# An eight-core attention layer: K, V and Q of the next head made in units between the key tiles of the current head

## The chip, the cores and the metric

The kernel runs on the eight cores of one Trainium2 chip, all with the same program on other data: each core has one of two batch entries and a quarter of its 8192 positions. The metric is the device time of the slowest core, in microseconds. No core waits for another.

## The reference

One layer of a bidirectional encoder: a hybrid mixer (a gated linear recurrence beside latent attention), cross-attention into a memory of 256 tokens, and a ConvFFN. The change touches the latent attention alone:

```python
q = (c_q @ w_uq).reshape(B_, S_, MLA_HEADS, QK_HEAD)          # 8 heads of 96 = 64 + 32 rotary
kv = (c_kv @ w_ukv).reshape(B_, S_, MLA_HEADS, QK_NOPE + V_DIM)
k = jnp.concatenate([k_nope, k_rope_h], axis=-1)
q = rms_norm(q, q_norm)
k = rms_norm(k, k_norm)                                       # then rotary on the last 32
s = jnp.einsum('bhqd,bhkd->bhqk', q_blk, kh).astype(jnp.float32) * scale
p = jax.nn.softmax(s, axis=-1)
return jnp.einsum('bhqk,bhkd->bhqd', p.astype(vh.dtype), vh)  # per block of 128 queries
```

A core makes K and V for all 8192 keys of its batch entry from the latent CKVN, and Q for its own 2048 queries and two halo positions.

## The kernel before

Every instruction is recorded by `op(engine, fn, reads, writes)` in program order; each engine runs its own list in that order and waits on the counters of the other engines for what it reads and writes. So the order in which Python calls `op` is the order in which each engine works, and an instruction that waits holds back all behind it on its engine.

The stages follow each other with barriers: input projection and recurrence (to about 1740 us), attention over heads (to about 3725 us), output projection, cross-attention, FFN. The change lies in the attention stage.

There are eight PSUM banks. `PS()` hands out banks 0 to 4 in turn, to scores and to everything else; bank 5 is `SSK`, the sums of squares of K; `PSACC()` hands out 6 and 7, the accumulators of the outputs. `SCRB()` hands out eight SBUF scratch buffers in turn. K, V, Q and 1/norm of K (`KT`, `VV`, `QT`, `RK`) have two buffers each, by the head's parity.

`kgen(h)` (L970) runs over 16 blocks of 512 keys. For each: one matmul for K (L976), Square on ScalarE (L981), scaling into `KT` on VectorE (L983), and eight one-column matmuls (L991, L993) that read Square's result and sum it over features. At its end VectorE, then Ln and Exp on ScalarE turn the sums into `rk` (L997 to L1000). `vgen(h)` (L1002) has per block four matmuls (L1012) and a cast (L1016). The queries are made at the head of `do_head(h)` (L1020) in five blocks of 410: two matmuls for q (L1033), two for its rotated partner (L1040), Square (L1047), a matmul with ones, Ln and Exp (`fm_rstd`, L413, L418, L421), and five operations on VectorE (L1050 to L1064).

Then the sweep: for each of five query blocks over 64 key tiles of 128, with the scores two tiles ahead (`LOOK`). `qk(t)` is the score matmul (L1075), `expv(t)` the exponential on ScalarE with `rk` as its scale (L1083), and the value matmul into the accumulator (L1085), whose 65th row sums the weights. After tile 63 VectorE takes the reciprocal of that row (L1099). The rest of the block, `fin` (L1102), is kept pending and issued when the next block is at t = `DEFER` = 8: a matmul that spreads the reciprocal over 64 rows (L1104), a copy of the accumulator on ScalarE that waits for the reciprocal (L1107), and the product on VectorE (L1109). The last `fin` of a head follows its last block at once.

The order over heads is: K and V of head 0; then for each head h the K and V of head h+1, the Q of head h, the sweep of head h.

Of the kernel before, what the change touches and what calls it, by code (L numbers as in the profile page):

```python
# [14 lines left out]
EPS = 1e-6  # L15
# [204 lines left out]
def _build(CH, dbg, stop, holder):  # L220
# [37 lines left out]
    with ExitStack() as st:  # L258
# [711 lines left out]
        def kgen(h):  # L970
            kt = KT[h % 2]
            rk = RK[h % 2]
            for kb in range(NKB):
                c0 = kb * 512
                pk = PS()
                op("pe", lambda e, pk=pk, c0=c0: e.matmul(pk.ap[0:64, :], lhsT=WUKV.ap[:, h * 128:h * 128 + 64],  # L976
                                                      rhs=CKVN.ap[:, c0:c0 + 512], start=True, stop=True),
# [3 lines left out]
                op("act", lambda e, sq_ap=sq_ap, pk=pk: e.activation(out=sq_ap[0:64, 0:512], in_=pk.ap[0:64, :], func=AF.Square),  # L981
                   reads=[pk], writes=[sq])
                op("dve", lambda e, pk=pk, c0=c0: e.tensor_scalar(out=kt.ap[0:64, c0:c0 + 512], in0=pk.ap[0:64, :],  # L983
                                                                 scalar1=ppc("gk", 0, slice(0, 64)), scalar2=None, op0=ALU.mult),
                   reads=[pk, PP, sq], writes=[kt])

                def mms(e, sq_ap=sq_ap, kb=kb, c0=c0):
                    ins = None
                    for i in range(4):
# [7 lines left out]
            op("dve", lambda e: e.tensor_scalar(out=rk.ap[:, 0:NKT], in0=SSK.ap[:, 0:NKT], scalar1=1.0, scalar2=96.0 * EPS,  # L997
                                                op0=ALU.mult, op1=ALU.add), reads=[SSK], writes=[rk])
            op("act", lambda e: e.activation(out=rk.ap[:, 0:NKT], in_=rk.ap[:, 0:NKT], func=AF.Ln), reads=[rk], writes=[rk])
            op("act", lambda e: e.activation(out=rk.ap[:, 0:NKT], in_=rk.ap[:, 0:NKT], func=AF.Exp, scale=-0.5), reads=[rk], writes=[rk])  # L1000

        def vgen(h):  # L1002
            vv = VV[h % len(VV)]
            vv3 = VV3[h % len(VV)]
            for kb in range(NKB):
# [3 lines left out]
                def mmv(e, pv=pv, c0=c0):  # L1009
# [6 lines left out]
                op("dve", lambda e, pv=pv, kb=kb: e.tensor_copy(out=vv3[:, kb * 4:(kb + 1) * 4, 0:64],  # L1016
                                                             in_=pv.ap[:, 0:256].rearrange("p (t c) -> p t c", c=64)),
                   reads=[pv], writes=[vv])

        def do_head(h):  # L1020
            kt = KT[h % 2]
            rk = RK[h % 2]
            vv = VV[h % len(VV)]
            vv3 = VV3[h % len(VV)]
            qt = QT[h % 2]
            for (q0, n) in qblocks:
# [3 lines left out]
                def mmq(e, pq=pq, q0=q0, n=n):  # L1030
# [6 lines left out]
                def mmr(e, pr=pr, q0=q0, n=n):  # L1037
# [9 lines left out]
                op("act", lambda e, sq_ap=sq_ap, pq=pq, n=n: e.activation(out=sq_ap[0:96, 0:n], in_=pq.ap[0:96, 0:n], func=AF.Square),  # L1047
                   reads=[pq], writes=[sq])
                rb = fm_rstd([(sq, sq_ap[0:96, 0:n], 96, 0)], 96, n, 96.0, SCRB)
                op("dve", lambda e, pq=pq, rb=rb, q0=q0, n=n: e.scalar_tensor_tensor(  # L1050
# [471 lines left out]
```

How the kernel before makes its waits and increments, by code:

```python
                def body(engobj, ops=ops, e=e):  # L106
                    for waits, fn, tok in ops:
                        for k, v in waits:
                            engobj.wait_ge(sems[k], v)
                        if fn is None:
                            continue
                        ins = fn(engobj)
                        if tok[0] == e:
                            ins.then_inc(sems[e], 1)
                        else:
                            ins.then_inc(sems[tok[0]], 16)
```

## Time and profile before

| | |
|---|---|
| median of the runs | 5251.71 us (2 runs, 5232.23 and 5271.19) |
| the profiled execution | 5231.66 us, span of its slowest core 5229.8 us |
| spans of the eight cores | 5215.1 to 5229.8 us, granted clock 0.735 to 0.738 |
| TensorE matmul / weight load busy | 3121.9 us (60%) / 1137.0 us (22%) |
| ScalarE busy | 2648.2 us (51%) |
| VectorE busy | 2100.4 us (40%) |
| GpSimd busy | 113.9 us (2%) |

Busy shares are averages over stages with different limits; the attention stage has to be read from its own stretches. A matmul's duration holds its way through the array, so matmuls overlap and a busy TensorE isn't TensorE at its peak. The granted clock is given as a share of 2.4 GHz: 0.50 is 1.2 GHz. Times in the timeline count from the start of the span.

### The profile page before, as it was taken

How to read it: one execution, taken by the hardware profiler on the slowest of the kernel's cores; microseconds unless marked ns; L12 is line 12 of the kernel's file. 1: busy time of each engine (PE TensorE's matmuls, PEld its weight loads, DVE VectorE, ACT ScalarE, POOL GpSimd, SP SyncE). 2: the span in 40 equal slices, each digit the busy share in tenths (PEclk: the TensorE clock that was granted, in tenths of full speed). 3: DMA queues.
4: the chain of work that ended last, by engine and by line, in shares of the span. 5: the costliest groups of instructions: out<-in, count | busy, mean ns of one | idle time of the engine just before them, and what ended most of it. 6: DMA issues, size and time to landing. Idle time of an engine off the chain costs nothing.

```text
span 5229.8 us, 55749 instructions; the slowest of 8 cores (5215.1 to 5229.8 us)
## 1 busy us (share of the span) xinstructions
PE 3121.9 (60%) x12941; PEld 1137.0 (22%) x13008; DVE 2100.4 (40%) x3299; ACT 2648.2 (51%) x4734; POOL 113.9 (2%) x194
## 2 busy tenths in 40 slices
PE   2333333343321487879797979788577444577776
PEld 1111111111110222222222222222122111233332
DVE  1555555555445422130312130311201333588888
ACT  1544445454445286859595959588500222233333
POOL 1000000000000000000000000000000000000000
PEclk6666656666655587979796979799755555799999
DMA  4011100100100000000000000000021000211111
GB/s 99 25 27 33 36 30 23 33 17 20 33 24 0 8 1 1 1 1 1 1 1 1 1 1 1 1 1 1 1 81 24 0 0 0 37 25 25 25 25 65
DMA packets 54851, 95.46 MB, mean 18 GB/s; under 512 B 8308, under 2 KB 32404, under 8 KB 54552
## 3 DMA queue, kind: packets, MB, share of 16 engines
q1 hardware_dynamic: 18152, 63.40, 3.8%
q0 software_dynamic: 36400, 28.51, 3.8%
q8 instruction: 135, 2.21, 0.2%
q14 instruction: 164, 1.34, 0.1%
HBM read 112.02 MB, written 8.39 MB: 23 GB/s over the span
## 4 chain that ended last, share of the span: by engine, by line
PE 42%; DVE 21%; ACT 18%; issue 14%; DMA 3%; POOL 1%; DVEq 1%; ACTq 1%; POOLq 0%; SPq 0%
PE ps L1085 13%; PE ps L1075 7%; ACT arena L1083 4%; DVE arena L659 3%; PE ps L642 3%; DVE arena L1354 3%; DVE arena L387 3%; PE ps L1377 2%; PE ps L1179 2%; ACT arena L1349 2%; PE ps L396 2%; DVE arena L1381 2%; ACT arena L981 1%; PE ps L976 1%; PE ps L991 1%
## 5 line engine op out<-in xcount | busy, mean ns | idle before, releaser
L1083 ACT ACTIVATE arena<-ps,arena 128x410 bf16<-128x410 f32 x2560 | 1313.2, 599 | 92.8 <-PE ps L1075 80.3
L1085 PE MATMUL ps<-arena 128*65 128x410 bf16 x2560 | 863.7, 337 | 72.5 <-ACT arena L1083 27.9
L1075 PE MATMUL ps<-arena 96*128 96x410 bf16 x2560 | 864.3, 343 | 40.4 <-DVE arena L1064 40.4
L1099 DVE RECIPROCAL arena<-ps 1x410 f32<-1x410 f32 x40 | 108.7, 2718 | 1198.9 <-PE ps L1085 1198.9
L1085 PEld LDWEIGHTS ps<-arena 128*65 128x65 bf16 x2560 | 276.7, 108 | 1004.7 <-issue 1004.5
L396 PE MATMUL ps<-arena 128*128 128x128 bf16 (+1 forms) x944 | 116.7, 301 | 603.7 <-DVE arena L387 603.7
L381 ACT ACTIVATE arena<-arena 128x1024 bf16<-128x1024 f32 (+2 forms) x118 | 124.5, 1055 | 573.0 <-issue 221.7
L1342 PE MATMUL ps<-arena 128*128 128x412 bf16 (+1 forms) x1760 | 320.3, 339 | 75.4 <-DVE arena L1354 54.3
L670 PE MATMUL ps<-arena 128*128 128x512 bf16 (+1 forms) x88 | 47.4, 539 | 487.9 <-DVE arena L664 423.2
L1354 DVE SCALAR_TENSOR_TENSOR arena<-ps,arena 128x410 f32<-128x410 f32 (+1 forms) x440 | 272.9, 641 | 46.1 <-ACT arena L1349 22.5
L1377 PE MATMUL ps<-arena 128*128 128x512 bf16 x682 | 205.5, 414 | 140.2 <-DVE arena L1365 97.9
L1349 ACT ACTIVATE arena<-ps,arena 128x410 f32<-128x410 f32 (+1 forms) x220 | 139.7, 679 | 290.1 <-PE ps L1342 290.1
L659 DVE SCALAR_TENSOR_TENSOR arena<-arena 128x512 f32<-128x512 f32 (+1 forms) x264 | 184.8, 700 | 207.4 <-ACT arena L655 187.4
L1075 PEld LDWEIGHTS ps<-arena 96*128 96x128 bf16 x2560 | 247.1, 97 | 73.2 <-issue 64.4
L413 PE MATMUL ps<-arena 128*128 128x512 bf16 (+4 forms) x152 | 67.1, 514 | 315.9 <-ACT arena L868 73.2
L1381 DVE TENSOR_TENSOR arena<-arena,ps 128x512 f32<-128x512 f32 x352 | 228.9, 685 | 51.9 <-PE ps L1377 45.7
L396 PEld LDWEIGHTS ps<-arena 128*128 128x128 bf16 (+1 forms) x944 | 89.3, 136 | 648.0 <-issue 648.0
L1342 PEld LDWEIGHTS ps<-arena 128*128 128x128 bf16 x1760 | 168.0, 98 | 228.2 <-issue 105.1
L981 ACT ACTIVATE arena<-ps 64x512 bf16<-64x512 f32 x128 | 75.5, 590 | 248.3 <-PE ps L976 248.3
L387 DVE SCALAR_TENSOR_TENSOR arena<-arena 128x1024 bf16<-128x1024 f32 (+2 forms) x118 | 151.5, 1284 | 99.0 <-POOL arena L385 94.7
L983 DVE TENSOR_SCALAR arena<-ps,arena 64x512 bf16<-64x512 f32 x128 | 95.1, 743 | 215.4 <-ACT arena L981 215.3
L991 PE MATMUL ps<-arena 64*128 64x1 bf16 x512 | 90.7, 177 | 148.5 <-ACT arena L981 148.5
(193 smaller groups left out, 3931.5 us busy)
## 6 DMA issues: line engine op xcount, KB each, us to landing
arena<-xs SPq DMA_DIRECT2D x96, 512.0 KB, 22.2
arena<-w_up POOLq DMA_DIRECT2D x22, 512.0 KB, 5.7
out<-arena SPq DMA_DIRECT2D x16, 512.0 KB, 2.7
arena<-w_down POOLq DMA_DIRECT2D x11, 512.0 KB, 5.1
arena<-w_in POOLq DMA_DIRECT2D x8, 360.0 KB, 4.4
arena<-gvec SPq DMA_DIRECT2D x4, 512.0 KB, 6.9
arena<-w_mem_kv POOLq DMA_DIRECT2D x1, 2048.0 KB, 21.2
arena<-w_out POOLq DMA_DIRECT2D x2, 1024.0 KB, 24.5
```

The lines of the kernel that those rows point to most:

```text
L387: op("dve", lambda e: e.scalar_tensor_tensor(out=hb.ap[0:n], in0=x_ap, scalar=rs, in1=gb.ap[0:n], op0=ALU.mult, op1=ALU.mult), reads=[xbuf ...
L396: ins = e.transpose(pbf[:, kc * 128:kc * 128 + n], hb.ap[0:n, kc * 128:(kc + 1) * 128], IDENT.ap[0:n, 0:n])
L642: ins = e.matmul(pb.ap[:, 0:n], lhsT=WIN3[:, kc, ct * 128:(ct + 1) * 128], rhs=HT3[:, kc, 0:n], start=(kc == 0), stop=(kc == 7))
L659: op("dve", lambda e, xc=xc, ct=ct, cwo=cwo, tp=tp: e.scalar_tensor_tensor(out=xc.ap[:, 0:n], in0=XR3[:, ct, tp:tp + n], scalar=PP.ap[:, c ...
L1075: op("pe", lambda e, pb=pb, t=t: e.matmul(pb.ap[:, 0:n], lhsT=kt.ap[0:96, t * 128:(t + 1) * 128], rhs=qt.ap[0:96, q0:q0 + n], start=True, ...
L1083: op("act", lambda e, pb=pb, pt_=pt_, t=t: e.activation(out=pt_.ap[:, 0:n], in_=pb.ap[:, 0:n], func=AF.Exp, scale=rk.ap[:, t:t + 1]), read ...
L1085: op("pe", lambda e, pt_=pt_, t=t: e.matmul(po.ap[0:65, 0:n], lhsT=vv3[:, t, :], rhs=pt_.ap[:, 0:n], start=(t == 0), stop=(t == NKT - 1)), ...
L1342: ins = e.matmul(pg.ap[:, 0:n + 2], lhsT=wu4[:, kc, s, jj * 128:(jj + 1) * 128], rhs=HNT3[:, kc, t0:t0 + n + 2], start=(kc == 0), stop=(kc ...
L1349: op("act", lambda e, c_=c_, pg=pg, wsrc=wsrc, wb=wb, bsrc=bsrc, bb=bb, n=n: e.activation(out=c_.ap[:, 0:n], in_=pg.ap[:, 1:n + 1], func=A ...
L1354: op("dve", lambda e, c_=c_, pg=pg, wsrc=wsrc, wb=wb, tp=tp, n=n: e.scalar_tensor_tensor(out=c_.ap[:, 0:n], in0=pg.ap[:, tp:tp + n], scala ...
L1377: ins = e.matmul(pb.ap[:, :], lhsT=at3[:, jj, o0:o0 + 128], rhs=wd3[:, jj, half * 512:(half + 1) * 512], start=(jj == 0), stop=(jj == GP - 1))
L1381: op("dve", lambda e, pb=pb, xt=xt, half=half: e.tensor_tensor(out=xt.ap[:, half * 512:(half + 1) * 512], in0=xt.ap[:, half * 512:(half + ...
```

## The change

The generation of K, V and Q is cut into units: 16 for K and one for its end, 16 for V, 5 for Q, 38 a head. Those of head 0 run ahead of the sweeps, one after the other. Those of head h+1 are handed to `do_head(h)` as a list `bg`, and one is issued after the value matmul of tile t-2 at t = 10, 17, 24, 31, 38, 45, 52 and 59 of each query block: eight a block, 40 places for 38 units, in the order K, K's end, V, Q. So blocks 1 and 2 of a head get the K units, block 3 K's end and seven of V, block 4 eight of V, block 5 the last of V and the five of Q. What is left over would follow the head.

The banks are divided: scores take 0 to 2 in turn (`PSQ`), units and `fin` 3 and 4, Q units 3 to 5. `DEFER` goes from 8 to 4. The instructions of a unit are those of the old loop bodies, with the same operands.

```diff
--- before.py
+++ after.py
+        ps_pool = [[0, 1, 2, 3, 4]]
         def PS():
-            b = psum[psi[0] % 5]
+            pool = ps_pool[0]
+            b = psum[pool[psi[0] % len(pool)]]
             psi[0] += 1
             return b
+        psq = [0]
+        def PSQ():
+            b = psum[psq[0] % 3]
+            psq[0] += 1
+            return b
+        def with_pool(pool, fn):
+            if pool is None:
+                return fn()
+            old_ = ps_pool[0]
+            ps_pool[0] = pool
+            try:
+                return fn()
+            finally:
+                ps_pool[0] = old_
...
-        def kgen(h):
+        def kgen_units(h):
...
-            for kb in range(NKB):
+            def unit(kb):
...
+            def final():
...
+            for kb in range(NKB):
+                units.append((lambda kb=kb: unit(kb), [3, 4]))
+            units.append((final, [3, 4]))
+            return units
-        def vgen(h):
+        def vgen_units(h):
...
+            return [(lambda kb=kb: unit(kb), [3, 4]) for kb in range(NKB)]
-        def do_head(h):
+        def qgen_units(h):
...
+            return [(lambda q0=q0, n=n: unit(q0, n), [3, 4, 5]) for (q0, n) in qblocks]
+        def gen_units(h):
+            return kgen_units(h) + vgen_units(h) + qgen_units(h)
+        def do_head(h, bg):
...
                 def qk(t, q0=q0, n=n):
-                    pb = PS()
+                    pb = PSQ()
...
                 LOOK = 2
-                DEFER = 8
+                DEFER = 4
                 for t in range(NKT + LOOK):
...
                     if t == DEFER and fin_pending:
-                        fin_pending.pop(0)()
+                        with_pool([3, 4], fin_pending.pop(0))
+                    if t >= 10 and (t - 10) % 7 == 0 and bg:
+                        u, pool = bg.pop(0)
+                        with_pool(pool, u)
...
             while fin_pending:
-                fin_pending.pop(0)()
+                with_pool([3, 4], fin_pending.pop(0))
+            while bg:
+                u, pool = bg.pop(0)
+                with_pool(pool, u)
-        kgen(0)
-        vgen(0)
+        for u_, _pool in gen_units(0):
+            u_()
         for h_ in range(8):
-            if h_ < 7:
-                kgen(h_ + 1)
-                if len(VV) > 1:
-                    vgen(h_ + 1)
-            do_head(h_)
-            if h_ < 7 and len(VV) == 1:
-                vgen(h_ + 1)
+            do_head(h_, gen_units(h_ + 1) if h_ < 7 else [])
```

`unit(kb)` of K holds the body of the old loop over key blocks, `final` the old tail of `kgen`, and the units of V and Q the bodies of theirs.

## Rows read from the trace of the kernel before

**Rows 1.** Page, 40 equal slices: busy tenths of PE, tenths of clock
```profile
PE   2333333343321487879797979788577444577776
...
PEclk6666656666655587979796979799755555799999
```

**Rows 2.** Page, costliest groups: busy us, mean ns, idle before, releaser
```profile
L1083 ACT ACTIVATE arena<-ps,arena 128x410 bf16<-128x410 f32 x2560 | 1313.2, 599 | 92.8 <-PE ps L1075 80.3
```

**Rows 3.** Windows: us; PE, PEld, DVE, ACT, POOL busy; clock, DMA, GB/s
```profile
1791.00:1840.00 49.00, 31.22 (x214) 19.54 (x215) 19.59 (x35) 10.10 (x20) 0.00 (x0) 0.50 0.00 1
...
1858.00:2038.00 180.00, 166.54 (x651) 43.91 (x651) 16.83 (x12) 166.10 (x325) 0.00 (x0) 0.97 0.00 1
2038.00:2087.00 49.00, 31.08 (x214) 19.46 (x214) 19.17 (x34) 10.46 (x19) 0.00 (x0) 0.50 0.00 1
```

**Rows 4.** Timeline, VectorE, head 1's first and last reciprocal: start, us, engine, line
```profile
2141.70 2.72 DVE L1099 RECIPROCAL arena<-ps 1x410 f32<-1x410 f32 x1 [35.71 <-PE ps L1085]
...
2280.13 2.72 DVE L1099 RECIPROCAL arena<-ps 1x410 f32<-1x410 f32 x1 [28.64 <-PE ps L1085]
```

**Rows 5.** Timeline, end of head 0 and head 1's first exponential
```profile
2033.01 2.72 DVE L1099 RECIPROCAL arena<-ps 1x410 f32<-1x410 f32 x1 [28.38 <-PE ps L1085]
...
2035.88 1.59 PE L1104 MATMUL ps<-arena 1*64 1x410 f32 x2 [2.97 <-DVE arena L1099]
...
2037.40 0.64 PE L976 MATMUL ps<-arena 128*64 128x512 bf16 x1
...
2106.84 0.60 ACT L1083 ACTIVATE arena<-ps,arena 128x410 bf16<-128x410 f32 x1 [4.25 <-PE ps L1075]
```

**Rows 6.** Timeline, sweep of head 0 around a block end
```profile
1996.49 1.12 ACT L1083 ACTIVATE arena<-ps,arena 128x410 bf16<-128x410 f32 x2
...
1997.34 0.33 PE L1085 MATMUL ps<-arena 128*65 128x410 bf16 x1 [0.16 <-PE ps L1085]
...
1998.04 0.68 PE L1075 MATMUL ps<-arena 96*128 96x410 bf16 x3
1998.31 2.72 DVE L1099 RECIPROCAL arena<-ps 1x410 f32<-1x410 f32 x1 [28.56 <-PE ps L1085]
1998.53 0.60 ACT L1083 ACTIVATE arena<-ps,arena 128x410 bf16<-128x410 f32 x1 [0.91 <-PE ps L1075]
...
2003.97 24.55 ACT L1083 ACTIVATE arena<-ps,arena 128x410 bf16<-128x410 f32 x48 [0.48 <-PE ps L1075]
```

**Rows 7.** Timeline, K and V generation for head 1
```profile
2038.14 0.59 ACT L981 ACTIVATE arena<-ps 64x512 bf16<-64x512 f32 x1 [1.80 <-PE ps L976]
...
2038.87 0.16 PE L991 MATMUL ps<-arena 64*128 64x1 bf16 x1 [0.83 <-ACT arena L981]
...
2039.76 0.64 PE L976 MATMUL ps<-arena 128*64 128x512 bf16 x1
...
2078.15 8.37 DVE L1016 CAST arena<-ps 128x256 bf16<-128x256 f32 x16
```

**Rows 8.** Timeline, ScalarE, Q generation of head 1: two Squares
```profile
2085.54 0.51 ACT L1047 ACTIVATE arena<-ps 96x410 bf16<-96x410 f32 x1 [6.79 <-PE ps L1033]
...
2088.19 0.49 ACT L1047 ACTIVATE arena<-ps 96x410 bf16<-96x410 f32 x1
```

**Rows 9.** Timeline, TensorE, value matmuls after a block end of head 6
```profile
3611.26 0.52 PE L1085 MATMUL ps<-arena 128*65 128x410 bf16 x1 [0.83 <-ACT arena L1083]
...
3611.94 0.53 PE L1085 MATMUL ps<-arena 128*65 128x410 bf16 x1
```

**Rows 10.** Timeline, ScalarE, the pending copy inside a sweep
```profile
2002.02 0.49 ACT L1107 ACTIVATE arena<-ps 64x410 f32<-64x410 f32 x1
2002.41 1.08 ACT L1083 ACTIVATE arena<-ps,arena 128x410 bf16<-128x410 f32 x2
```

**Rows 11.** Windows of 1 us, after that block end and at head 0's end
```profile
3611.00:3612.00 1.00, 0.74 (x3) 0.25 (x4) 1.00 (x1) 1.00 (x3) 0.00 (x0) 0.63 0.02 8
2034.00:2035.00 1.00, 0.00 (x0) 0.00 (x0) 1.00 (x1) 0.00 (x0) 0.00 (x0) 0.65 0.00 0
```

More of the change, by code:

```diff
@@ L968, in _build @@
             op("dve", lambda e, kt_=kt_: e.tensor_copy(out=kt_.ap[64:96, :], in_=ETS.ap[64:96, :]), reads=[ETS], writes=[kt_])
-        def kgen(h):
+        def kgen_units(h):
             kt = KT[h % 2]
             rk = RK[h % 2]
-            for kb in range(NKB):
+            units = []
+            def unit(kb):
                 c0 = kb * 512
                 pk = PS()
-                op("pe", lambda e, pk=pk, c0=c0: e.matmul(pk.ap[0:64, :], lhsT=WUKV.ap[:, h * 128:h * 128 + 64],
-                                                      rhs=CKVN.ap[:, c0:c0 + 512], start=True, stop=True),
+                op("pe", lambda e: e.matmul(pk.ap[0:64, :], lhsT=WUKV.ap[:, h * 128:h * 128 + 64],
+                                            rhs=CKVN.ap[:, c0:c0 + 512], start=True, stop=True),
                    reads=[WUKV, CKVN], writes=[pk])
@@ L996, in kgen, with unit, mmv @@
                 op("pe", mms, reads=[sq, ETS, ONESB], writes=[SSK])
[L997 to L1000, printed above, removed]
-        def vgen(h):
+            def final():
+                op("dve", lambda e: e.tensor_scalar(out=rk.ap[:, 0:NKT], in0=SSK.ap[:, 0:NKT], scalar1=1.0, scalar2=96.0 * EPS,
+                                                    op0=ALU.mult, op1=ALU.add), reads=[SSK], writes=[rk])
+                op("act", lambda e: e.activation(out=rk.ap[:, 0:NKT], in_=rk.ap[:, 0:NKT], func=AF.Ln), reads=[rk], writes=[rk])
+                op("act", lambda e: e.activation(out=rk.ap[:, 0:NKT], in_=rk.ap[:, 0:NKT], func=AF.Exp, scale=-0.5),
+                   reads=[rk], writes=[rk])
+            for kb in range(NKB):
[3 more added lines that the diff above has]
+        def vgen_units(h):
             vv = VV[h % len(VV)]
             vv3 = VV3[h % len(VV)]
-            for kb in range(NKB):
+            def unit(kb):
                 c0 = kb * 512
                 pv = PS()
-                def mmv(e, pv=pv, c0=c0):
+                def mmv(e):
                     ins = None
@@ L1015, in vgen, with unit, mmq @@
                 op("pe", mmv, reads=[CKVN, WUKV], writes=[pv])
-                op("dve", lambda e, pv=pv, kb=kb: e.tensor_copy(out=vv3[:, kb * 4:(kb + 1) * 4, 0:64],
-                                                             in_=pv.ap[:, 0:256].rearrange("p (t c) -> p t c", c=64)),
+                op("dve", lambda e: e.tensor_copy(out=vv3[:, kb * 4:(kb + 1) * 4, 0:64],
+                                                  in_=pv.ap[:, 0:256].rearrange("p (t c) -> p t c", c=64)),
                    reads=[pv], writes=[vv])
-        def do_head(h):
[L1021 to L1024, printed above, removed]
+            return [(lambda kb=kb: unit(kb), [3, 4]) for kb in range(NKB)]
+        def qgen_units(h):
             qt = QT[h % 2]
-            for (q0, n) in qblocks:
+            def unit(q0, n):
                 pq = PS()
                 pr = PS()
-                def mmq(e, pq=pq, q0=q0, n=n):
+                def mmq(e):
                     ins = None
@@ L1035, in mmq, with mmr @@
                     return ins
-                def mmr(e, pr=pr, q0=q0, n=n):
+                def mmr(e):
                     ins = None
```

31 lines of the change are left out of this document (17 added, 14 removed).

## The prediction

> **What bounds the kernel now.** I read first where the span goes, in fortieths: from about the 14th to the 29th slice TensorE and its clock swing together, eight times up and down, and these swings are the eight heads [rows 1]. The group of the exponentials says what one head costs at least: 2560 of them, 1313.2 us busy, a quarter of the span [rows 2]. The windows show the two kinds of stretch. In the attention sweep (1858 to 2038 us) ScalarE is busy for 166.10 of 180 us at a granted clock of 0.97, so ScalarE with its handshake with TensorE is the bound. In the generation of K and V (1791 to 1840, 2038 to 2087 us) no engine comes near to full: ScalarE has 10 of 49 us, TensorE 31, at a clock of 0.50, that is 1.2 GHz [rows 3]. It is a chain of waits, and it lies bare.
>
> The same event in two heads gives the period: the last reciprocal of head 0 starts at 2033.01, the last of head 1 at 2280.13, 247.1 us later [rows 4, 5]. Inside it, the first exponential of head 1 starts at 2106.84 [rows 5], 34.86 us before that head's first reciprocal at 2141.70; from there four more query blocks take 138.4 us, 34.61 each [rows 4].
>
> **What the change takes away.** K, V and Q generation of heads 1 to 7 leave the bare stretches. What stays at a head's end is the pending `fin`: the reciprocal starts at 2033.01, its two matmuls at 2035.88, and the next PE work can start at 2037.40 [rows 5]. Now that work is the first score matmul of the next head; at the low clock ScalarE follows a matmul's start by 0.7 us (2037.40 to 2038.14) [rows 5, 7]. So the exponentials start again about 5.1 us after the reciprocal, the first block still starts at the low clock and takes its 34.86, and the bare period is 5.1 + 34.9 + 138.4 = 178.4 us. The room is 247.1 - 178.4 = 68.7 us a head, for seven generations 481 us. (K1 and V1 lie before head 0, Q7 before head 7; the parts are the same.)
>
> **What comes back inside the sweep.** First how the sweep runs. Exponentials come every 0.511 us (48 in 24.55). Two start in a pair at 1996.49; the value matmul of the first starts at 1997.34, 0.85 after its exponential started. A score matmul starts 0.17 later, and its exponential follows a score matmul by 0.49 (1998.04 to 1998.53) [rows 6]. Three tiles ahead makes a ring of 0.85 + 0.17 + 0.49 = 1.51 us, against 3 x 0.511 = 1.53: there is no slack. Whatever a unit adds on TensorE before the next score matmul, or on ScalarE before the next exponential, is added to the time. I count from the start of exp(t-2), with the engines in program order: QK(t), PV(t-2), unit, QK(t+1); exp(t-2), Square or others, exp(t-1).
>
> *K unit, 16 a head, clock high.* PV at 0.85, the K matmul at 1.02, Square not before 1.55 (0.49 and 102 columns more), where exp(t-1) would have started at 0.51. Square takes 0.59 and ends at 2.14 [rows 7]. The eight one-column matmuls need it: at about 0.2 after it, then 0.89 at the low clock (2038.87 to 2039.76) [rows 7]; at the high clock between half of that and all, I take 0.6. QK(t+1) starts at 2.99, its exponential at 3.48 instead of 1.53: 1.95 us (1.8 to 2.2). *Clock low.* A tile costs 0.68 us instead of 0.51 (value matmuls at 3611.26 and 3611.94) [rows 9]; TensorE is the bound. The unit adds 0.74 to Square's start, 0.59, 0.2, 0.89, 2.42 in all, with nothing over it; with seven tiles at +0.17 it costs 3.61 against the fast sweep.
>
> *Q unit, 5 a head.* High: four matmuls from 1.02, Square at 1.68. In the trace Square to the next ScalarE slot, through the ones-matmul, Ln and Exp, is 2.65 us at the low clock (2085.54 to 2088.19) [rows 8]; I take 2.37 at the high one. exp(t-1) starts at 4.05 instead of 0.51: 3.54. Low: TensorE's four matmuls and the chain come to 3.8, with the seven tiles 5.0.
>
> *V unit, 16.* Only four 64-column matmuls, and a cast on VectorE: 16 casts in 8.37 us bound the bare stretch, so four matmuls take under 0.5 [rows 7]. In the ring I take 0.2 (0 to 0.45). VectorE was nine tenths idle in the sweep (16.83 of 180 us) [rows 3] and hides the cast and all of K's and Q's VectorE work; if it did not, each K unit would add 0.74 more.
>
> *K's end:* Ln and Exp on 64 columns, 0.6. *`fin` at t = 4 instead of 8:* the copy waits for the reciprocal, which ends 2.72 after its start. exp(0) starts 0.22 after that same start (1998.31, 1998.53) [rows 6], so exp(2) is through at 1.75; ScalarE stands for 1.1 us, and TensorE from 2.0 to 2.87 (2033.01 to 2035.88) and then for its two matmuls, 0.8 at the high clock as half of 1.59 [rows 5]. QK(5) comes at 3.7 and exp(5) at 4.2 instead of 2.8: 1.42 late. In the old place `fin` costs the copy's slot of 0.39 (2002.02 to 2002.41) [rows 10] and 0.48 of idle ahead of 2003.97 [rows 6], 0.87. So +0.55 in four blocks a head, 2.2.
>
> The other changes (the banks split 3 for scores and 2 for units, K and Q tiles of the other parity) I cost at nothing: QK(t) needs exp(t-3) finished, which PV(t-3) had already waited for, and units come seven tiles apart, so their banks are read by then. Without that cover a unit would wait for VectorE's five operations in Q, some 1 us each time.
>
> **The clock is the disputed term.** At an ordinary block end TensorE has three score matmuls at 1998.04 and then nothing until exp(0), started at 1998.53, has ended [rows 6]; the clock mostly stays at 2.4 GHz over such pauses: 0.97 over the sweep [rows 3]. Once it did fall behind one, of 0.83 us before 3611.26: the stretch from 3611 to 3612 shows 0.63, and the tiles ran at the low pace [rows 9, 11]. At a head's end it falls in the stretch from 2034 to 2035, under 2 us after the reciprocal's start [rows 5, 11]. A K unit holds TensorE for 1.1 us and then gives it 0.6 us of one-column work; a Q unit leaves it idle for about 2.1 us. Both are at or beyond the pause that once brought the clock down. Between two units seven dense tiles follow, and a dense start brings it back (the first block of head 1, which starts low and has no `fin`, took 34.86 against 34.61 - 0.87: it lost little over a microsecond). So I put half of the K and Q units at each level: K 16 x 2.78 = 44.5, Q 5 x 4.27 = 21.4; half of the block ends with `fin` so close behind them another 0.5 each, 2.0.
>
> The Trainium skill (TensorE: Matmul & The Clock Gate, section "A second HAM failure mode: psum-queue depth-cycling") tells of a kernel whose matmul groups had short idles between them, often enough that the clock swung and throughput fell. By that rule the mixed sum below holds, 5268; by the rows of the ordinary block ends, where it mostly stayed high, the sum would be 5135.
>
> **Sum per head:** 44.5 + 21.4 + 3.2 (V) + 0.6 + 2.2 + 2.0 = 73.9, against a room of 68.7: +5.2 us, times seven = +36. The profiled execution took 5231.66 us (span 5229.8); 5231.7 + 36 = 5268. Its own time is the lower of the two shown, 0.4% under their median of 5251.71; I forecast against 5231.7.
>
> **Rivals.** (1) *The clock stays high.* For it: 0.97 over a sweep with four block ends in it [rows 3]. Against: the fall at 3611 [rows 11]. 16 x 1.95 + 5 x 3.54 + 3.2 + 0.6 + 2.2 = 54.9; 13.8 under the room, x7 = -97: 5135. With the eight matmuls at 0.45, V at nothing and `fin` at nothing it is about 47, 5080.
> (2) *Slower: the K and Q units pin the clock at 1.2 GHz* from unit to unit. For it: all of the generation runs at 0.50, with TensorE busy for 31 of 49 us [rows 3]. 16 x 3.61 + 5 x 5.0 + 3.2 + 0.6 + 2.2 + 3.4 (four `fin` at the low clock: 0.8 more each for the matmuls) = 92.2; 23.5 over the room, x7 = +165: 5396. It decides for slower from about 5336, where three quarters of the units are at the low clock.
> (3) *Hidden after all*: a unit costs only ScalarE's slots, 0.5 for K, 1.4 for Q, as if the engines did not wait for each other: 8 + 7 + 0.6 = 15.6, -372: 4860. Against it stands the ring without slack.
>
> **From these the numbers.** Forecast 0.39 (own range 5190 to 5335), rival (1) 0.30, rival (2) 0.26, rival (3) 0.05. What can be told from no change here is about 2%: under 5127 or over 5336. Rival (1) straddles the lower line, 0.19 under and 0.11 over; so faster 0.24, same 0.50, slower 0.26. The range 5080 to 5420 leaves out rival (3), the far end of (1) and that of (2).
>
> **What would show it.** No bare stretch at 0.50 between the sweeps; the distance of the last reciprocals of two heads about 252 us (233 in rival (1), 271 in (2)); K blocks of 8 units at 34.6 + 22, V blocks at 34.6 + 2, the Q block at 34.6 + 21; the granted clock in K and Q blocks between 0.5 and 1, about 0.7, and near 1 in V blocks; idle of the exponentials put down to QK or Square's matmul; the low-clock pace of 0.68 in part of the tiles. I am wrong if K blocks take under 50 us, which refutes the ring, or if VectorE ends the waits.

## The result: 5313.95 us, 1.4% slower

| | before | after |
|---|---|---|
| median of the runs | 5238.1 us (10 runs, 5229.99 to 5285.06) | 5313.95 us (11 runs, 5309.71 to 5359.11) |
| ratio after to before | | 1.0142, 95% interval 1.0106 to 1.0178 |
| span of the profiled execution, slowest core | 5229.8 us | 5336.6 us |
| the same, core 6 | 5227.7 us | 5289.1 us |
| TensorE / ScalarE busy, core 6 | 3119.7 / 2649.2 us | 3208.2 / 2703.0 us |

The interval lies clear of 1, so the change made the kernel slower, but by less than the 2% that the prediction took as the least that can be told. In the profiled execution of the changed kernel the cores of one die ran at a lower clock, so I read core 6, which is on the other die.

The page of core 6 shows the two things that matter: the clock's row, and the group of the exponentials, with its idle time and who ended it.

```profile
PEclk7566666666555588878787878789755555799999
...
L1120 ACT ACTIVATE arena<-ps,arena 128x410 bf16<-128x410 f32 x2560 | 1376.7, 598 | 189.9 <-PE ps L1112 153.1
```

Against [rows 1] the clock no longer swings between 7 and 9 from head to head; it stays at 7 and 8. The exponentials take the same time each as in [rows 2] (598 ns, 599 before), but ScalarE now stands 189.9 us ahead of them instead of 92.8, most of it waiting for score matmuls.

The windows of core 6, cut at the reciprocals of head 1, show the five query blocks one by one (columns as in [rows 3]):

```profile
2056.99:2119.41 62.42, 50.97 (x203) 17.57 (x204) 9.24 (x10) 39.79 (x73) 0.00 (x0) 0.76 0.00 1
2119.41:2180.75 61.34, 52.98 (x203) 17.91 (x202) 9.24 (x10) 39.86 (x73) 0.00 (x0) 0.69 0.00 1
2180.75:2218.49 37.74, 35.63 (x160) 10.90 (x159) 6.41 (x10) 34.37 (x67) 0.00 (x0) 0.89 0.00 1
2218.49:2255.27 36.78, 33.98 (x164) 10.95 (x163) 6.71 (x11) 34.08 (x65) 0.00 (x0) 0.95 0.01 1
2255.27:2313.93 58.66, 45.03 (x159) 13.44 (x157) 18.66 (x28) 43.05 (x80) 0.00 (x0) 0.80 0.00 1
```

The first two hold the 16 K units (the first also the head's start), the next two V (the third block also K's end), the last Q. Before, a block took 34.6 us at a clock of 1.00 and the generation came on top, 247.1 us a head in all [rows 4, 5]. Now it is 256.9 in this head: the second block, with nothing but K units, takes 61.3 us at a mean clock of 0.69, the Q block 58.7 at 0.80.

One K unit at close range, in the timeline of core 6 (start, us, engine, line; L997 is the K matmul, L1002 Square, L1012 and L1014 the one-column matmuls, L1112 and L1122 scores and values, L1120 the exponential):

```profile
2133.71 0.55 PE L1112 MATMUL ps<-arena 96*128 96x410 bf16 x1
2134.07 0.49 PE L1122 MATMUL ps<-arena 128*65 128x410 bf16 x1
2134.49 0.40 PE L997 MATMUL ps<-arena 128*64 128x512 bf16 x1
2134.99 0.59 ACT L1002 ACTIVATE arena<-ps 64x512 bf16<-64x512 f32 x1 [1.35 <-PE ps L997]
2135.49 1.07 ACT L1120 ACTIVATE arena<-ps,arena 128x410 bf16<-128x410 f32 x2
2135.73 0.16 PE L1012 MATMUL ps<-arena 64*128 64x1 bf16 x1 [0.83 <-ACT arena L1002]
...
2136.56 0.35 PE L1112 MATMUL ps<-arena 96*128 96x410 bf16 x1
...
2137.06 1.59 ACT L1120 ACTIVATE arena<-ps,arena 128x410 bf16<-128x410 f32 x3 [0.50 <-PE ps L1112]
...
2138.58 0.54 PE L1122 MATMUL ps<-arena 128*65 128x410 bf16 x1
...
2141.10 0.45 PE L997 MATMUL ps<-arena 128*64 128x512 bf16 x1
```

Square follows the K matmul by 0.50 us, with ScalarE idle for 1.35 before it. TensorE stands for 0.83 until Square is through, then the eight one-column matmuls run from 2135.73 to 2136.56, and only then comes the next score matmul: the order that the sum was built on. The durations show the clock: 0.55 for a score matmul ahead of the unit (low), 0.35 behind it (high), and at 2138.58 it is low again. From one unit to the next it swings once up and once down. This one took 6.61 us from K matmul to K matmul for seven tiles, which in a free sweep take 3.58.

### The profile page after: what moved, and what is told of

Read it like the earlier page. It is cut to its first block, busy times and chain, and to the rows that moved or that the text cites. A ratio compares the mean times of both kernels' runs of the same rounds, so it can differ in the third digit from the quotient of the medians.

```text
span 5336.6 us, 54896 instructions; the slowest of 8 cores (5289.1 to 5336.6 us)
## 1 busy us (share of the span) xinstructions
PE 3345.7 (63%) x13008; PEld 1203.1 (23%) x13008; DVE 2101.4 (39%) x3299; ACT 2724.2 (51%) x4734; POOL 114.2 (2%) x194
## 4 chain that ended last, share of the span: by engine, by line
PE 48%; DVE 19%; ACT 15%; issue 13%; DMA 2%; POOL 1%; DVEq 1%; ACTq 0%; POOLq 0%; SPq 0%
PE ps L1122 15%; PE ps L1112 11%; DVE arena L678 3%; PE ps L661 3%; PE ps L1378 3%; DVE arena L406 3%; PE ps L1215 2%; PE ps L415 2%; DVE arena L1390 2%; DVE arena L1417 2%; ACT arena L1385 2%; ACT arena L1002 1%; PE ps L1413 1%; ACT arena L1120 1%; DVE arena L1139 1%
## 5 line engine op out<-in xcount | busy, mean ns | idle before, releaser
L1120 ACT ACTIVATE arena<-ps,arena 128x410 bf16<-128x410 f32 x2560 | 1396.6, 599 | 197.0 <-PE ps L1112 153.0
L1122 PE MATMUL ps<-arena 128*65 128x410 bf16 x2560 | 1065.2, 416 | 130.1 <-ACT arena L1120 85.5
L1112 PE MATMUL ps<-arena 96*128 96x410 bf16 x2560 | 1066.0, 422 | 5.2 <-DVE arena L1091 5.2
L1122 PEld LDWEIGHTS ps<-arena 128*65 128x65 bf16 x2560 | 301.1, 118 | 1132.8 <-issue 1122.0
L1378 PE MATMUL ps<-arena 128*128 128x412 bf16 (+1 forms) x1760 | 377.9, 386 | 22.1 <-DMA arena<-w_up 16.3
L689 PE MATMUL ps<-arena 128*128 128x512 bf16 (+1 forms) x88 | 47.6, 541 | 487.8 <-DVE arena L683 425.3
L1413 PE MATMUL ps<-arena 128*128 128x512 bf16 x704 | 226.4, 461 | 117.6 <-DVE arena L1401 101.3
L1112 PEld LDWEIGHTS ps<-arena 96*128 96x128 bf16 x2560 | 280.2, 110 | 70.3 <-issue 57.9
L1390 DVE SCALAR_TENSOR_TENSOR arena<-ps,arena 128x410 f32<-128x410 f32 (+1 forms) x440 | 273.9, 641 | 46.9 <-ACT arena L1385 23.2
L432 PE MATMUL ps<-arena 128*128 128x512 bf16 (+4 forms) x152 | 61.3, 476 | 282.8 <-ACT arena L887 73.2
L1378 PEld LDWEIGHTS ps<-arena 128*128 128x128 bf16 x1760 | 189.6, 109 | 211.0 <-issue 37.4
L1139 DVE RECIPROCAL arena<-ps 1x410 f32<-1x410 f32 x40 | 108.7, 2718 | 321.7 <-PE ps L1122 321.7
L1045 DVE CAST arena<-ps 128x256 bf16<-128x256 f32 x128 | 54.6, 427 | 407.4 <-PE ps L1112 205.1
L661 PE MATMUL ps<-arena 128*128 128x512 bf16 (+1 forms) x704 | 178.8, 418 | 0.0
## 6 DMA issues: line engine op xcount, KB each, us to landing
arena<-xs SPq DMA_DIRECT2D x96, 512.0 KB, 23.2
```

The costliest lines, as they stand in the source:

```text
L661: ins = e.matmul(pb.ap[:, 0:n], lhsT=WIN3[:, kc, ct * 128:(ct + 1) * 128], rhs=HT3[:, kc, 0:n], start=(kc == 0), stop=(kc == 7))
L1112: op("pe", lambda e, pb=pb, t=t: e.matmul(pb.ap[:, 0:n], lhsT=kt.ap[0:96, t * 128:(t + 1) * 128], rhs=qt.ap[0:96, q0:q0 + n], start=True, ...
L1120: op("act", lambda e, pb=pb, pt_=pt_, t=t: e.activation(out=pt_.ap[:, 0:n], in_=pb.ap[:, 0:n], func=AF.Exp, scale=rk.ap[:, t:t + 1]), read ...
L1122: op("pe", lambda e, pt_=pt_, t=t: e.matmul(po.ap[0:65, 0:n], lhsT=vv3[:, t, :], rhs=pt_.ap[:, 0:n], start=(t == 0), stop=(t == NKT - 1)), ...
L1378: ins = e.matmul(pg.ap[:, 0:n + 2], lhsT=wu4[:, kc, s, jj * 128:(jj + 1) * 128], rhs=HNT3[:, kc, t0:t0 + n + 2], start=(kc == 0), stop=(kc ...
L1390: op("dve", lambda e, c_=c_, pg=pg, wsrc=wsrc, wb=wb, tp=tp, n=n: e.scalar_tensor_tensor(out=c_.ap[:, 0:n], in0=pg.ap[:, tp:tp + n], scala ...
```

## The experiments

Each run was made beside runs of the kernel before on the same chip; ratios are to those. The block times are distances between the reciprocals, as means over heads 1 to 6, on core 6 (core 0 for before, V only, the one-piece half, and the last two rows of the table); clocks are means over the block. "Start" is the first block with what stands between two heads. In the first two of the three rows at the end (K bare) the Q units lie in block 3, where the clock is 0.89, and 1.00 with the filling.

| kernel | ratio (95%) | start | 2 | 3 | 4 | 5 | period | clock in 2 / 5 |
|---|---|---|---|---|---|---|---|---|
| before | | 108.3 | 34.5 | 34.6 | 34.7 | 34.8 | 247.0 | 1.00 / 1.00 |
| after | 1.0142 (1.0106 to 1.0178) | 63.2 | 61.5 | 37.9 | 36.9 | 57.6 | 257.1 | 0.69 / 0.83 |
| fin at 8 | 1.0087 (1.0059 to 1.0116) | 63.3 | 61.5 | 38.7 | 35.4 | 55.7 | 254.7 | 0.66 / 0.86 |
| filled K | 0.9944 (0.992 to 0.9967) | 57.3 | 54.1 | 36.7 | 36.8 | 58.0 | 242.9 | 0.97 / 0.81 |
| fin at 8, filled K and Q | 0.9827 (0.9793 to 0.9861) | 57.4 | 52.5 | 36.8 | 35.4 | 51.4 | 233.5 | 0.99 / 1.00 |
| V only | 0.9934 (0.9909 to 0.996) | 102.4 | 35.3 | 34.6 | 34.7 | 34.7 | 241.7 | 1.00 / 1.00 |
| divided | 0.9944 (0.9925 to 0.9963) | 60.9 | 57.6 | 38.6 | 35.6 | 49.7 | 242.4 | 0.69 / 0.91 |
| one piece, half | 0.979 (0.976 to 0.9821) | 53.7 | 50.5 | 37.0 | 35.5 | 55.5 | 232.1 | 0.86 / 0.87 |
| divided, half | 0.9624 (0.9604 to 0.9644) | 50.2 | 46.9 | 38.1 | 35.3 | 50.1 | 220.6 | 0.93 / 0.92 |
| divided, half, filled | 0.9552 (0.953 to 0.9575) | 50.1 | 45.2 | 36.8 | 35.3 | 47.7 | 215.2 | 1.00 / 1.00 |
| K bare, pipelined, half | 0.9465 (0.9447 to 0.9484) | 55.4 | 35.4 | 50.5 | 34.7 | 34.4 | 210.4 | 1.00 / 1.00 |
| the same, Q filled | 0.9437 (0.9413 to 0.9461) | 56.0 | 35.4 | 47.6 | 34.7 | 34.5 | 208.2 | 1.00 / 1.00 |
| all bare, K pipelined, half | 0.9549 (0.9525 to 0.9573) | 80.3 | 34.8 | 34.6 | 34.7 | 34.7 | 218.9 | 1.00 / 1.00 |

My theory before the runs: each unit costs its waits in program order, because the ring of three tiles has no slack, and the clock that falls in them costs as much again. Rivals: the early `fin`; the three score banks; the waits alone, with the clock a mere sign of them.

**The early fin.**

```diff
-                DEFER = 4
+                DEFER = 8
```

> The changed kernel with fin back at t = 8. The blocks of head 7, which has no units, took 36.1 to 37.3 us in the changed kernel against 34.4 to 35.8 before. If the early fin does that (TensorE held until the reciprocal is through, and the clock falling behind it), these blocks come back to 34.6, and the whole kernel loses about 2 us in each of 32 blocks, 50 to 65 us, to some 5255. If the score banks (3 instead of 5) do it, nothing changes: blocks of 36 to 37 us, 5314.

Measured 5281.94 us. The block with V units alone shows it cleanly, changed kernel against this one (for the first see 2218.49 above):

```profile
2221.76:2256.90 35.14, 32.88 (x164) 10.57 (x163) 6.71 (x11) 33.59 (x65) 0.00 (x0) 1.00 0.00 1
```

36.78 us at 0.95 against 35.14 at 1.00. The blocks of head 7 came back from between 36.1 and 37.3 to 34.6. But the whole got only 32 us faster, not 50 to 65: in the K blocks (61.5 and 61.5) nothing came back, and the third block grew from 37.9 to 38.7. In the changed kernel the early `fin` looks like this on core 6 at a K block's start (L1139 is the reciprocal's line, 2119.41; L1147 the copy; L1144 its two matmuls):

```profile
2122.22 0.51 ACT L1147 ACTIVATE arena<-ps 64x410 f32<-64x410 f32 x1 [0.84 <-DVE arena L1139]
...
2122.37 1.62 PE L1144 MATMUL ps<-arena 1*64 1x410 f32 x2
...
2124.60 2.65 ACT L1120 ACTIVATE arena<-ps,arena 128x410 bf16<-128x410 f32 x4 [0.89 <-PE ps L1112]
```

0.84 of idle for the reciprocal, 0.89 more behind the matmuls, which at the low clock take 1.62. Why the K blocks gain nothing from the later `fin` was not tested.

**The banks, and V by itself.** The units of V alone stay in the sweep; K of head h+1 and Q of head h are bare as before; `fin` at 8.

```diff
         for h_ in range(8):
-            do_head(h_, gen_units(h_ + 1) if h_ < 7 else [])
+            for u_, _pool in (kgen_units(h_ + 1) if h_ < 7 else []) + qgen_units(h_):
+                u_()
+            do_head(h_, vgen_units(h_ + 1) if h_ < 7 else [])
```

> Only the V units run inside the sweeps (fin at t = 8, banks divided as in the changed kernel); K of head h+1 and Q of head h stand bare ahead of the sweep as before. The units have no wait in them: I expect 0.1 to 0.2 us each against 0.54 bare, so 8.6 - 2.4 = 6 us a head, 5195 against 5238 (ratio 0.992). If the three score banks cost something of their own, all blocks grow by 1 us or more and it is no faster than before.

Measured 5204.66, as expected. Its windows: a block with eight V units, then one with none, both on three score banks.

```profile
2128.32:2163.56 35.24, 32.86 (x164) 10.56 (x163) 6.71 (x11) 33.63 (x65) 0.00 (x0) 1.00 0.00 1
2163.56:2197.88 34.32, 32.74 (x132) 8.68 (x131) 3.29 (x2) 32.94 (x65) 0.00 (x0) 1.00 0.01 1
```

The blocks without a unit take 34.6 as a mean against 34.6 before: the three banks cost nothing. A V unit costs (35.3 - 34.6) / 8 = 0.1 us in the sweep against 0.5 bare. Work without a wait in it interleaves well.

**Is it the clock?** In the K unit, where TensorE would stand for Square, it now gets four matmuls that nobody reads, in all heads but the first.

```diff
+                if h > 0:
+                    pd = PS()
+                    def dummy(e):
+                        ins = None
+                        for i in range(4):
+                            ins = e.matmul(pd.ap[:, :], lhsT=CKVN.ap[:, i * 128:(i + 1) * 128], rhs=CKVN.ap[:, 0:512],
+                                           start=True, stop=True)
+                        return ins
+                    op("pe", dummy, reads=[CKVN], writes=[pd])
                 def mms(e):
```

> The changed kernel with four matmuls of 512 columns, whose result nobody reads, between a K unit's matmul and its eight one-column ones, where TensorE otherwise stands for about 1.1 us and waits for Square. If the low clock is what makes a K unit cost 3.1 us instead of the 1.95 of the high clock, the K blocks fall from 61.5 towards 36.6 + 8 x 1.95 = 52 us, at a granted clock near 1, and the kernel gets faster by up to 130 us although it does more work. If the waits alone make the cost, K blocks stay at 61.5 or grow, by up to 8 x 0.6 = 5 us, some +70 us.

Measured 5204.48: 109 us less than the changed kernel, with 448 matmuls more. The second K block on core 6:

```profile
2097.71:2151.58 53.87, 50.04 (x232) 18.65 (x235) 9.24 (x11) 38.33 (x73) 0.00 (x0) 0.97 0.00 1
```

53.87 us at 0.97 against 61.34 at 0.69. The chain of waits is still there, TensorE has four matmuls more to do in each unit, and the block is shorter. That settles the rival of the waits alone. The same for the Q units, and `fin` at 8:

```diff
+                if h > 0:
+                    filler(2)
                 rb = fm_rstd([(sq, sq_ap[0:96, 0:n], 96, 0)], 96, n, 96.0, SCRB)
+                if h > 0:
+                    filler(6)
```

> The changed kernel (units in one piece) with fin at t = 8 and matmuls that nobody reads in the waits of the K units (four) and of the Q units (two ahead of the ones-matmul, six behind it). By the clock theory all blocks run near 1: K blocks 52, Q block 35.4 + 5 x 3.5 = 53, V blocks 35.5, 232 us a head, some 5130, and this is the price of the waits alone: 4 us a head cheaper than before the change lets the rest, 14 us, be the clock's. If the Q block stays at 55 the clock is not its cost.

Measured 5136.69; its second and fifth block:

```profile
2091.86:2144.22 52.36, 48.87 (x232) 18.45 (x235) 9.24 (x11) 37.98 (x73) 0.00 (x0) 1.00 0.00 1
...
2216.73:2268.38 51.65, 46.33 (x196) 15.60 (x197) 18.67 (x28) 40.99 (x80) 0.00 (x0) 1.00 0.00 1
```

This is the changed kernel with the clock held up: 233.5 us a head, 13.5 less than before the change. So the units cost 233.5 - 178.4 = 55.1 us a head at the high clock, with their waits, their own work and whatever the filling adds, and the low clock, against the 254.7 with `fin` at 8 and nothing filled, another 21.2: seven times 21.2 is 148 us, and the medians of the two kernels lie 145 apart. The clock costs less than half of what the units cost without it, not "as much again".

**Take the waits out of program order.** Each unit is cut where it would wait, and the parts go to later tiles.

```diff
                 op("pe", lambda e: e.matmul(pk.ap[0:64, :], ...
+                yield
                 op("act", lambda e: e.activation(out=sq_ap[0:64, 0:512], in_=pk.ap[0:64, :], func=AF.Square),
...
+                yield
+                yield
                 op("pe", mms, reads=[sq, ETS, ONESB], writes=[SSK])
```

> The changed kernel with fin at t = 8 and each unit cut at its waits: K matmul at tile t, Square and scaling a tile later, the eight one-column matmuls two tiles after that; for Q the four matmuls, Square a tile later, the ones-matmul two tiles later, Ln, Exp and VectorE's part one more. Same instructions, no instruction waits for a chain begun right before it. If the waits in program order (and the clock that falls in them) are the cost, a K unit falls from 3.1 to its own slots, at most 0.2 + 0.5 + 0.6 = 1.3 us, a Q unit from 4.2 to about 2.2: K blocks 45 us, Q block 46, clock near 1, in all some 250 us less than the changed kernel, 5050. If it is the work itself that the sweep can't hold, K blocks stay above 55 us and the kernel above 5230.

Measured 5206.21, where I expected 5050: a miss. The Q block fell to 49.7, less far than the 46 I expected. The K block fell from 61.5 to 57.6 only (58.0 on core 0), and its clock stayed low:

```profile
2116.81:2175.67 58.86, 53.78 (x203) 18.80 (x202) 9.24 (x11) 39.39 (x73) 0.00 (x0) 0.67 0.00 1
```

TensorE is busy for 53.78 of 58.86 us, and still the clock is 0.67. The busy time misleads here: at the low clock the matmuls themselves last longer. Where the clock is high, the same block shows that the pause has only moved (L1133 scores, L1143 values, L1015 and L1017 the one-column matmuls, L1141 the exponential):

```profile
2135.29 0.17 PE L1015 MATMUL ps<-arena 64*128 64x1 bf16 x1
...
2136.14 0.35 PE L1133 MATMUL ps<-arena 96*128 96x410 bf16 x1
...
2138.24 0.40 PE L999 MATMUL ps<-arena 128*64 128x512 bf16 x1
...
2140.07 0.33 PE L1143 MATMUL ps<-arena 128*65 128x410 bf16 x1 [0.80 <-ACT arena L1141]
```

Square takes a slot on ScalarE, the exponential behind it comes late, and TensorE stands for 0.80 us at its value matmul, where it stood for 0.83 for Square itself. The eight one-column matmuls, 0.85 us (2135.29 to 2136.14), are still there too. Half of them sum a part that is the same for every head; made once, the rest is four:

```diff
-                        e.matmul(SSK.ap[:, t:t + 1], lhsT=sq_ap[0:64, i * 128:(i + 1) * 128], rhs=ONESB.ap[0:64, 0:1],
-                                 start=True, stop=False)
-                        ins = e.matmul(SSK.ap[:, t:t + 1], lhsT=ETS.ap[0:32, c0 + i * 128:c0 + (i + 1) * 128],
-                                       rhs=ONESB.ap[0:32, 0:1], start=False, stop=True)
+                        ins = e.matmul(SSK.ap[:, t:t + 1], lhsT=sq_ap[0:64, i * 128:(i + 1) * 128], rhs=ONESB.ap[0:64, 0:1],
+                                       start=True, stop=True)
```

> The divided units (as the run before with divided units) with four one-column matmuls in a K unit instead of eight: the part of the sum of squares that comes from the shared rotary rows is the same for all heads and is made once. There the eight took 0.84 us at either clock, so a unit loses 0.42 us and 112 units 47 us: some 5160. If these matmuls are also what lets the clock fall in the divided units (K blocks at 57.6 us with a mean clock of 0.68), the K blocks go well under 54 us and the clock up; if not, K blocks are 54 and the clock stays below 0.75.

Measured 5035.66, 170 us less than the divided kernel, where I expected the matmuls themselves to account for 112 x 0.42 = 47.

```profile
2068.77:2113.69 44.92, 36.09 (x172) 12.07 (x171) 9.24 (x11) 38.04 (x73) 0.00 (x0) 1.00 0.00 1
```

TensorE is busy for less of this block than of the one above, and the clock is 1.00. The 0.42 was wrong, as the unit shows (L1143 is here the score matmul, L1153 the value matmul, L1027 the one-column ones):

```profile
2076.70 0.33 PE L1153 MATMUL ps<-arena 128*65 128x410 bf16 x1 [0.80 <-ACT arena L1151]
...
2077.45 0.25 PE L1027 MATMUL ps<-arena 64*128 64x1 bf16 x4
2077.64 0.35 PE L1143 MATMUL ps<-arena 96*128 96x410 bf16 x1
```

The four hold up the next score matmul for 0.19 us, the eight for 0.85. So a unit loses about 0.65 us, 112 units 73 us, and the rest of the 170, some 95, goes with the clock. The pause of 0.80 is still there. To part dividing from halving, the halving alone, units in one piece:

```diff
-                DEFER = 4
+                DEFER = 8
```

(and in the unit of one piece the same four matmuls in place of eight)

> The changed kernel with units in one piece, fin at t = 8, and four one-column matmuls in a K unit instead of eight. Dividing alone left the K block at 57.6 us and a clock of 0.68, dividing and halving gave 47 us and 0.92. If the halving alone brings the clock back, K blocks here go to 49 or 50 us (2.13 - 0.42 = 1.7 us a unit) and the kernel to some 5100. If the pause for Square is enough to hold the clock down by itself, K blocks stay near 61.4 - 8 x 0.42 = 58 us and the clock near 0.7: some 5235.

Measured 5132.72, the K block 50.5 at 0.86. With the pause still there, the halving alone brought most of the clock back; the dividing alone did not. Dividing takes about 4 us off a K block with eight or with four (61.5 to 57.6, 50.5 to 46.9), halving about 11 (61.5 to 50.5, 57.6 to 46.9). Then the filling on top of the divided and halved units:

```diff
                    reads=[pk, PP, sq], writes=[kt])
+                if h > 0:
+                    filler(2)
                 yield
                 yield
...
                 sq_ap = sq.ap.bitcast(BF16)
                 yield
+                if h > 0:
+                    filler(2)
...
                 rb = SCRB()
                 yield
+                if h > 0:
+                    filler(3)
```

> The same plus matmuls whose result nobody reads, in places where TensorE would wait: two of 512 columns with a K unit's Square, two with a Q unit's Square, three ahead of its Ln. If the low clock is what is left of the cost, K blocks come to 35.4 + 8 x 1.1 = 44 us and the Q block to 46, clock above 0.95, and the kernel to some 5000. If the clock has no such part, each K unit gets 0.4 dearer: K blocks at 57, 5200 or more.

Measured 5002.71; K block 45.2 and Q block 47.7 at a clock of 1.00. The K block could only get 1.7 us out of it, since the clock was at 0.93 already.

With this run my theory can be checked at a clock that is high nearly throughout. One piece, eight and filled took 233.5 us a head; divided, four and filled takes 215.2, 18.3 less. Four instead of eight accounts for 16 x 0.65 = 10.4 of that, which leaves about 8 us a head for taking the chains apart, a rough estimate, since the two fillings are not equal. The other 215.2 - 178.4 = 36.8 us stay although no instruction waits for a chain begun right before it: 1.3 us a K unit, (45.2 - 34.6) / 8, and 2.6 a Q unit, (47.7 - 34.6) / 5, fillers included. In a ring without slack the units' own work on ScalarE and TensorE costs time, and it costs more than their waits do.

**Is the sweep the right place at all?** K bare again, but pipelined (the one-column matmuls of a block come three blocks after its K matmul) and with four one-column matmuls; V and the divided Q in the sweep.

```diff
+        def run_k(h):
+            us = kgen_units(h)
+            live = []
+            for u, _pool in us[:-1]:
+                live.append(u())
+                for g in list(live):
+                    next(g, None)
...
-            do_head(h_, gen_units(h_ + 1) if h_ < 7 else [])
+            if h_ < 7:
+                run_k(h_ + 1)
+            do_head(h_, vgen_units(h_ + 1) + qgen_units(h_ + 1) if h_ < 7 else [])
```

> K stands bare ahead of the sweep as before the change, but its 16 blocks are pipelined (a block's one-column matmuls come three blocks after its K matmul) with four one-column matmuls; V and the divided Q units run in the sweep, fin at t = 8. If the bare generation was dear only because each block waited for its own Square (2.46 us a block against 0.74 us of VectorE and 0.9 of TensorE), K takes 15 us a head: 178 + 15 + 2 + 14 = 209 us a head against 247, some 4970. If the clock and latencies set it anyway, K stays above 25 us and the kernel above 5040.

Measured 4955.91, near to the 4970 expected. The block with the head's start (bare K and the first V units in it) and the one with the Q units:

```profile
1991.12:2045.95 54.83, 46.94 (x244) 15.84 (x245) 18.72 (x27) 44.01 (x83) 0.00 (x0) 0.81 0.01 1
...
2081.35:2132.62 51.27, 40.56 (x157) 14.22 (x156) 18.25 (x27) 41.82 (x80) 0.00 (x0) 0.87 0.00 1
```

A start of 55.4 us as a mean, against the 40 of a head with nothing to generate ahead of it (39.5 in head 7): K costs 15, and the V units beside it under 1. The last step puts the filling of the Q units on top, with the same lines as above:

> K bare and pipelined, V and divided Q units in the sweep, as in the run before of that kind, plus matmuls that nobody reads in the Q units (two with Square, three ahead of Ln). The same filling took the Q block of the divided kernel from 50.3 to 47.7 us (mean clock 0.91 to 1.00): here from 50.8 to 48, 7 x 2.8 = 20 us, some 4936. If the K blocks' clock ahead of it was the reason there, nothing changes: 4956.

Measured 4947.66, where I expected 4936 and its companion, on another chip, had 4955.91; the ratios 0.9437 and 0.9465 have intervals that overlap, so the kernels as a whole can't be told apart. The Q block went from 50.5 to 47.6, as expected. The two are the fastest kernels of the study, 5.4 and 5.6% under the one before.

And nothing interleaved at all:

```diff
-            do_head(h_, vgen_units(h_ + 1) + qgen_units(h_ + 1) if h_ < 7 else [])
+            if h_ < 7:
+                for u_, _pool in vgen_units(h_ + 1) + qgen_units(h_ + 1):
+                    run_unit(u_)
+            do_head(h_, [])
```

> No interleaving at all: K pipelined with four one-column matmuls, V and Q bare ahead of the sweep. What interleaving V and Q is worth by itself: V bare 8.5 us against 16 x 0.1, Q bare 20 us against 50.8 - 34.6 = 16.2, 11 us a head, x7 = 77: 5033 against 4956. If bare Q and V overlap with each other or the clock after them is better than thought, the difference is under 40 us.

Measured 5006.42.

```profile
2000.89:2082.02 81.13, 63.89 (x301) 21.86 (x302) 37.00 (x60) 51.55 (x98) 0.00 (x0) 0.68 0.00 1
2082.02:2117.20 35.18, 32.70 (x132) 8.69 (x131) 3.29 (x2) 33.24 (x65) 0.00 (x0) 1.00 0.01 1
```

Interleaving V and Q is worth 44 us by the ratios (0.0084 of 5235), 50 by the medians and 60 by the periods (7 x 8.5, from 218.9 - 210.4), in each case less than the 77 I had worked out from the old bare times. This kernel with nothing interleaved is 231 us under the one before (5237.84 beside it), the one with V and Q in the sweep 275 us (5231.12 beside it): more than four fifths come from pipelining and halving K's generation where it stood. No run parts the two there. In the old bare chain the eight took 0.89 us [rows 7] and four take 0.19 or less, so of the 28 us a head that the start lost (108.3 to 80.3) the halving may be up to 16 x 0.7 = 11, an estimate.

## Why the prediction was right

The forecast was 5268, +0.7% with a range of 5080 to 5420; measured were 5313.95 and +1.4%. The direction, the room and the ring held. Two terms of the sum were too small, the K unit and `fin`; what brings the clock down was only half understood; and the sum meets the medians in part by luck.

- **The room, 68.7 us a head.** It held. A head without units ahead of it starts with a block of 39.5 us (head 7); the sum had 5.1 + 34.9 = 40.0. All generation of the seven heads did leave the bare stretches.
- **No slack in the ring.** It held, with its 0.49 (0.50 measured from K matmul to Square) and its order. In the list of waits of head 1 on core 6 none of the longer waits of ScalarE or TensorE is ended by VectorE. With the clock held up the units cost 55.1 us a head; rival (1) had worked out 54.9, and its 5135 is what the filled kernel took, 5136.7. That agreement is luck: its K units took 2.2 us each instead of 1.95 (+4 a head), its Q units 3.4 instead of 3.54 (-1), V and K's end came 1 lower, and with `fin` at 8 the 2.2 of `fin` are not in it.
- **The one-column matmuls.** I took 0.6 for eight, between half of the 0.89 and all of it. They take 0.83 at the high clock (2135.73 to 2136.56). The upper bound was right: they hardly get faster with the clock. The Trainium skill (TensorE: Matmul & The Clock Gate, section "LDWEIGHTS (loading the stationary operand)") gives the time of a weight load by its columns, over 1.2 GHz whatever the rows, which for 128 columns is 0.107 us, an estimate of 0.85 for eight; the trace agrees with 0.83 for these eight. It does not for the four of the halved kernel, for which the same figure gives 0.43 and which took 0.19; there the measurement decides.
- **K unit, 2.78.** Measured (61.5 - 36.6) / 8 = 3.1, against the unit-free blocks of head 7 in the same kernel. Two things make the difference. I put half of the units at the low level, and the mean of 0.69 in the block says that it stood low for 62% of the time; and at the high clock a unit takes (52.5 - 34.6) / 8 = 2.2, not 1.95. With these and the forecast's own 3.61 for the low clock, 0.38 x 2.2 + 0.62 x 3.61 = 3.1. I had taken the pause as the only thing that brings the clock down. With the pause left in and four one-column matmuls for eight it came back from 0.66 to 0.86, so those matmuls have the larger part in it.
- **Q unit, 4.27.** Measured (57.6 - 36.6) / 5 = 4.2. At the full clock (51.4 - 34.6) / 5 = 3.4, for which I had 3.54.
- **V unit, 0.2.** 0.1 or less.
- **fin, 2.2 and another 2.0 for its clock.** This was the other miss. In head 7, where no unit is near, the blocks take 36.1 to 37.3 (36.6 as a mean) instead of 34.6, with a mean clock of 0.91 to 0.95: about 2 us each, 8 a head instead of 4.2. I had counted seven heads; head 7 has four such blocks too, against its own blocks before 7 us more in all.

The measured period parts as follows: K units 63.2 - 40.0 = 23.2 in the first block and 61.5 - 36.6 = 24.9 in the second, K's end with seven V units 1.3, eight V units 0.3, Q 21.0, four `fin` 8.0. That is 78.7 against a room of 68.7: 10 us a head, 70, and 7 for head 7. The 77 lie near to the 76 between the medians, but that is better than it should be: on core 6 of the two profiled executions the last reciprocal of the attention comes 70.9 us later (3785.7 against 3714.8), and the spans lie 61.4 apart. What makes the 10 us between them, behind the attention, was not looked into.

Rival (2), the clock pinned low, was nearer to the truth than rival (1) for the K blocks, wrong for V, and no nearer for Q. Rival (3) had nothing for it.

What stays open is what it is in the eight one-column matmuls that brings the clock down. Going to four took away half of them, most of their time (0.85 to 0.19 us) and the change between weights of 64 and of 32 rows, all at once. And the pause of 0.8 us was in every kernel that had K units in the sweep and was not filled, the divided ones too, so no run has the eight without either the pause or the filling.

## What to carry to other kernels

Before you interleave work into a loop, add up the loop's own ring from latencies, not from busy shares: here ScalarE looked like the bound, and the ring beside it had 0.02 us to spare. Work that touches neither ScalarE nor a wait (V, 0.1 us instead of 0.5) goes in almost free. A unit that takes a slot on the full engine costs that slot even when no instruction of it waits (K 1.3 us, Q 2.6), and issued in one piece it costs the round trip as well (2.2 and 3.4), and then the clock that falls in it (3.1 and 4.2). And a bare stretch that is dear because each step waits for its own predecessor should first be pipelined where it stands, and rid of what is the same for every head: that was worth 231 us, the interleaving on top of it 44 to 60.

## What the runs showed of the hardware that I had not expected

**Pause and one-column matmuls together bring the clock down.** For the K blocks the runs give this:

| K unit | clock in block 2 |
|---|---|
| pause of 0.83 us, eight one-column matmuls | 0.69, 0.66 with `fin` at 8 |
| divided (pause of 0.80 us), eight | 0.69 |
| pause of 0.83 us, four | 0.86 |
| divided (pause of 0.80 us), four | 0.93 |
| pause filled, eight | 0.97, 0.99 with Q filled and `fin` at 8 |
| divided and filled, four | 1.00 |

Neither does it alone: with the pause filled, the eight leave the clock near 1, and with four the pause leaves it at 0.86 or more. Busy time in the profile is no measure of what keeps the clock up: in the divided kernel TensorE was busy for 53.78 of 58.86 us at a granted clock of 0.67, with half of the one-column matmuls for 36.09 of 44.92 at 1.00, and part of the first figure is the low clock itself, at which a score matmul shows 0.55 us instead of 0.34. 448 matmuls that nobody reads made the changed kernel 109 us faster.

**One-column matmuls of one kind are four times as quick as alternating ones.** In the K unit they alternate between weights of 64 and of 32 rows, each pair adding into one column, and follow each other at 0.104 us, 0.83 for eight. Four with 64 rows alone hold TensorE for 0.19 us. The halved kernels also make all 64 with 32 rows in one go, before the heads:

```profile
1710.96 1.84 PE L994 MATMUL ps<-arena 32*128 32x1 bf16 x64 [2.89 <-DVE arena L893]
```

That is 0.03 us each, although a window inside that stretch has the clock at 0.50. So neither the number of matmuls nor the rows of the weights set the 0.104, but the alternation; whether it is the change of rows or the adding of two results into one column, no run parts.
